# A hybrid attention stage in chunks of 128 tokens instead of 64, with the second gate's products among the heads

## The diff under test

- Chunks of 128 tokens. Scores are four diagonals of 128x128 and four squares of 64x64 below them; each has its own reference point for the exponents. A head has three state matmuls of 256 columns in one group, 14 output matmuls of 128x128, and one mean matmul on the sum of both squares, which DVE adds.
- Order of the products: b_v in both halves first, with the four decay matmuls between them, then b_k, b_q and two b_r per head, then all b_gb, then all b_out_gla. Each attention piece stands between two products; those of the last head between the b_gb.
- DVE does GpSimd's part (`differences`, `weigh`). GpSimd keeps the constants, which it makes after bdown1.
- The division of the logs by 16 goes into the scale of the exponentials; the DVE instruction at L2233 is gone.
- The norm reads the outputs from PSUM. Each head's result is split in the loop (`result_high` on ACT, `result_low` on DVE) instead of after it.

```diff
+    plan += tm("b_v", range(2))
     for h in range(4):
         plan += fm("b_k", [h]) + fm("b_q", [h]) + fm("b_r", [2 * h, 2 * h + 1])
+    plan += fm("b_gb", range(8)) + fm("b_out_gla", range(8))
...
+            token_products(5, "b_v", 0)
             for h in range(4):
+                out = open_bank(S, "gla_decay", h)
...
+            token_products(5, "b_v", 1)
+            GU, GO = Ring(range(3)), Ring([7, 3])
...
+            def gla_scores(h):
+                out = open_bank(S, "gla_scores", h)
+                w.wait_ge(*gla_vec("weighed", h))
+                for c in range(4):
+                    cs = slice(c * P, (c + 1) * P)
+                    e.matmul(out[:, cs], gla_e[:, 0, cs], gla_e[:, 1, cs], start=True, stop=True)
+                for c in range(4):
+                    keys, queries = slice(c * P, c * P + 64), slice(c * P + 64, (c + 1) * P)
+                    m = e.matmul(out[0:64, queries], gla_e[:, 2, keys], gla_e[:, 2, queries], start=True, stop=True)
...
+                outs = [open_bank(S, "gla_states", h, i) for i in range(2)]
+                w.wait_ge(*gla_act("kst", h))
...
+            for h in range(4):
+                gla_product("b_k", h)
+                if h >= 2:
+                    gla_mean_of_squares(h - 2)
+                if h >= 1:
+                    gla_scores(h - 1)
+                gla_product("b_q", h)
+                if h >= 1:
+                    gla_states(h - 1)
+                gla_product("b_r", 2 * h)
+                if h >= 1:
+                    gla_output(h - 1)
+                gla_product("b_r", 2 * h + 1)
+
+            gla_product("b_gb", 0)
+            gla_mean_of_squares(2)
+            gla_scores(3)
+            gla_product("b_gb", 1)
+            gla_states(3)
+            gla_product("b_gb", 2)
+            gla_output(3)
+            for i in (3, 4):
+                gla_product("b_gb", i)
+            gla_mean_of_squares(3)
+            for i in (5, 6, 7):
+                gla_product("b_gb", i)
             for i in range(8):
+                products(5, [("b_out_gla", i)], rows(g_hi, g_lo), lambda k: gla_vec("split", k))
...
+            for h in range(4):
+                take()
+                if h >= 2:
+                    inverse_rms_of(h - 2)
+                key_queries(h, 0)
                 if h >= 1:
+                    keys_copy(h - 1)
+                take()
+                exponentials(h)
+                key_queries(h, 1)
...
-                e.tensor_scalar(t, t, 1.0 / 16.0, None, ALU.mult).then_inc(gla.vec.up("log", h), 1)
...
+                e.tensor_tensor(q_to, blocks, blocks[:, :, 31:32].to_broadcast([P, 8, 64]), ALU.subtract).then_inc(gla_vec.up("diagonal", h), 1)
+                e.tensor_tensor(square_, spans, spans[:, :, 63:64].to_broadcast([P, 4, P]), ALU.subtract).then_inc(gla_vec.up("square", h), 1)
+                e.tensor_tensor(ks, spans[:, :, P - 1:P].to_broadcast([P, 4, P]), spans, ALU.subtract).then_inc(gla_vec.up("ks_diff", h), 1)
...
+            def weigh(h):
+                kq = gla_kq[:, :, :]
+                w.wait_ge(*gla_act("diagonal", h))
+                w.wait_ge(*gla_act("k", h))
+                w.wait_ge(*gla_act("q", h))
+                e.tensor_tensor(gla_e[:, 0:2, :], gla_e[:, 0:2, :], kq, ALU.mult).then_inc(gla_vec.up("weigh_diagonal", h), 1)
+                w.wait_ge(*gla_act("qi", h))
+                inter = gla_e[:, 3:6, :][:, 0:2 + h % 2:1 + h % 2, :]
+                e.tensor_tensor(inter, inter, kq, ALU.mult).then_inc(gla_vec.up("weigh_inter", h), 1)
...
+            for h in range(4):
+                take()
+                differences(h)
+                if h >= 1:
+                    mask_scores(h - 1)
+                if h >= 2:
+                    norm_and_gate(h - 2)
+                take()
+                if h >= 1:
+                    state_chain(h - 1)
+                weigh(h)
+                take()
+                if h >= 2:
+                    result_low(h - 2)
+                gla_gate(2 * h)
```

More of the change, by code:

```diff
@@ L686, in states @@
[L686 to L694, removed]
-                        to = outs[c % 2][:, (c - c0) // 2 * dv:(c - c0) // 2 * dv + dv]
-                        m = e.matmul(to, s.kst[half, c // 2, :], v[half, c // 2, v0:v0 + dv], start=True, stop=True)
-                    m.then_inc(filled.up(s.tag, "states", h, c0), 1)
@@ L1072, in tensor_program @@
+            gla_mean_of_squares(2)
[9 more added lines that the diff above has]
+                gla_product("b_gb", i)
             for i in range(8):
-                products(5, [("b_gb", i)])
-                products(5, [("b_out_gla", i)], rows(g_hi, g_lo), lambda k: gla.vec("split", k))
@@ new lines, in gla_squares, with gla_gate @@
+            def gla_squares(h):
+                for d in range(2):
+                    w.wait_ge(*filled("gla_o", h, d))
+                    if h >= 1:
+                        w.wait_ge(*filled("gla_mean", h - 1))
+                        w.wait_ge(*gla_vec("scaled", 2 * h - 1))
+                    e.activation(gla_sq[d], bank("gla_o", h, d), ACT.Square).then_inc(gla_act.up("square", h, d), 1)
+            def gla_gate(r):
+                w.wait_ge(*filled("b_r", r))
+                w.wait_ge(*(gla_vec("split", r - 4) if r >= 4 else gla_vec("sum", r)))
+                e.activation(gla_r[r % 4], bank("b_r", r), ACT.Sigmoid).then_inc(gla_act.up("r", r), 1)
@@ L2279, in vector_program @@
-            w.wait_ge(*gla.vec("gated", 7))
-            for i in range(8):
-                w.wait_ge(*gla.act("split", i))
-                e.tensor_tensor(g_lo[:, i, :], gla_o[:, i, :], g_hi[:, i, :].bitcast(F32), ALU.subtract).then_inc(gla.vec.up("split", i), 1)
+            w.wait_ge(*gla_pool("mask"))
+            e.tensor_copy(gla_mask[:, :], gla_sc[:, :, :].rearrange("p c t -> p (c t)")).then_inc(gla_vec.up("mask"), 1)
+            for i in range(5):
+                take()
+            for h in range(4):
+                w.wait_ge(*filled("gla_decay", h))
+                e.tensor_scalar(gla_b[h], bank("gla_decay", h), col("gate_b", h), None, ALU.add).then_inc(gla_vec.up("z", h), 1)
+                emptied["gla_decay", h] = gla_vec("z", h)
@@ new lines, in vector_program @@
+            w.wait_ge(*gla_pool("const"))
+            for h in range(4):
+                t, zb = gla_r[h], gla_b[h]
+                w.wait_ge(*gla_act("lnz", h))
+                e.scalar_tensor_tensor(out=t, in0=zb, scalar=0.0, in1=t, op0=ALU.min, op1=ALU.subtract).then_inc(gla_vec.up("log", h), 1)
+                w.wait_ge(*gla_vec("log", h))
+                e.tensor_tensor_scan(zb, gla_reset[:, :], t, 0.0, ALU.mult, ALU.add).then_inc(gla_vec.up("sum", h), 1)
+            for i in range(4):
+                take()
```

652 lines of the change are left out of this document (253 added, 399 removed).

## What the kernel has to compute

```python
CHUNK = 64
def gla_chunked(q, k, v, log_a):              # 4 heads, keys of 128, values of 256
    qc = to_chunks(q) * (GLA_DK ** -0.5)
    kc, vc, gc = to_chunks(k), to_chunks(v), to_chunks(log_a)
    b = jnp.cumsum(gc, axis=3)
    b_last = b[:, :, :, -1:]
    b_ref = b[:, :, :, CHUNK // 2 - 1:CHUNK // 2]
    q_ref, k_ref = qc * jnp.exp(b - b_ref), kc * jnp.exp(b_ref - b)
    scores = jnp.where(causal, jnp.einsum('bhnid,bhnjd->bhnij', q_ref, k_ref), 0.0)
    o_intra = jnp.einsum('bhnij,bhnjv->bhniv', scores, vc)
    q_inter = q_ref * jnp.exp(b_ref)
    k_state = kc * jnp.exp(b_last - b)
    kv = jnp.einsum('bhncd,bhncv->nbhdv', k_state, vc)
    # states: state = state * exp(b_last) + kv, over the chunks; o_inter = q_inter @ state before the chunk
    return o_intra + o_inter

def hybrid_mixer(h, ...):
    z = h @ w_in                              # cb, cc, cu, q, k, v, g_lr, r, ga, gb
    y_conv = (cb * causal_short_conv(cc * cu, conv_w)) @ w_out_conv
    log_a = log_sigmoid(g_lr @ gate_w_up + gate_b) / 16
    o = gla_chunked(q, k, v, log_a)
    ...
```

## The kernel as it stood

| | |
|---|---|
| time of three runs | 2819.99, 2820.86 and 2821.61 us |
| the profiled execution | 2821.42 us |
| its span | 2819.7 us, the rest lies around it |
| TensorE busy | 2726.5 us, 97% |
| VectorE, ScalarE, GpSimd busy | 51%, 37%, 7% |
| stage, from b_glr's end to b_o | 303.44 us |

### Its profile

The page is one execution under the profiler, slowest core; times in us unless marked ns, Lnnn a source line. Parts: engine busy times, 40 slices in busy tenths (PEclk is TensorE's granted clock), DMA queues, the critical chain, the costliest instruction groups (busy, mean ns, idle before and its releaser), DMA issues.

```text
span 2819.7 us, 32073 instructions
## 1 busy us (share of the span) xinstructions
PE 2726.5 (97%) x13040; PEld 2201.4 (78%) x13040; DVE 1444.1 (51%) x2164; ACT 1035.6 (37%) x1598; POOL 202.6 (7%) x180
## 2 busy tenths in 40 slices
PE   7999899999999999999999999989999989999998
PEld 5887788888776667888888888878877768888887
DVE  6687577764455554655444544244334344544432
ACT  3676422222356563323333223222234432332321
POOL 0000100000004341000020000000001000100000
PEclk9999999999999999999999999999999979999999
DMA  7433255564310001232332333322222213223231
GB/s 279 135 120 105 75 177 174 173 209 126 101 53 16 23 8 60 83 104 91 103 92 90 98 97 97 98 80 92 98 75 90 68 38 98 90 90 104 89 103 56
DMA packets 78691, 278.87 MB, mean 99 GB/s; under 512 B 8576, under 2 KB 10944, under 8 KB 78160
## 3 DMA queue, kind: packets, MB, share of 16 engines
q1 hardware_dynamic: 78544, 276.82, 30.4%
HBM read 274.69 MB, written 2.10 MB: 98 GB/s over the span
## 4 chain that ended last, share of the span: by engine, by line
PE 92%; DVE 4%; ACT 3%; issue 1%; DMA 1%; SPq 1%; DVEq 0%; ACTq 0%
PE bank L545 26%; PE bank L546 25%; PE bank L547 25%; PE bank L946 3%; PE bank L613 1%; PE bank L615 1%; PE bank L614 1%; PE bank L927 1%; PE bank L909 1%; DVE w_lo L1621 1%; PE bank L953 1%; PE bank L488 1%; PE bank L751 1%; DMA raw<-in_hg_v 1%; PE bank L862 0%
## 5 line engine op out<-in xcount | busy, mean ns | idle before, releaser
L545 PE MATMUL bank<-h_hi,w_hi 128*128 128x512 f32 (+1 forms) x2224 | 869.0, 391 | 13.8 <-DVE h_lo L1723 6.8
L547 PE MATMUL bank<-h_hi,w_lo 128*128 128x512 f32 (+1 forms) x2224 | 860.4, 387 | 0.0
L546 PE MATMUL bank<-h_lo,w_hi 128*128 128x512 f32 (+1 forms) x2224 | 860.3, 387 | 0.0
L1621 DVE TENSOR_TENSOR w_lo<-raw,w_hi 128x1024 fp32r<-128x1024 f32 (+2 forms) x430 | 523.6, 1232 | 493.7 <-ACT w_hi L1092 493.5
L1092 ACT ACTIVATE w_hi<-raw 128x1024 fp32r<-128x1024 f32 (+2 forms) x430 | 434.9, 1032 | 408.8 <-PE bank L547 351.2
L545 PEld LDWEIGHTS bank<-h_hi,w_hi 128*128 128x128 f32 x2224 | 420.4, 189 | 102.4 <-DVE h_lo L1723 9.6
L547 PEld LDWEIGHTS bank<-h_hi,w_lo 128*128 128x128 f32 x2224 | 420.0, 189 | 85.6
L546 PEld LDWEIGHTS bank<-h_lo,w_hi 128*128 128x128 f32 x2224 | 420.5, 189 | 83.1 <-issue 0.7
L545 PE MATMUL bank<-mid_hi,w_hi 128*128 128x512 f32 (+1 forms) x770 | 290.3, 377 | 0.0
L546 PE MATMUL bank<-mid_lo,w_hi 128*128 128x512 f32 (+1 forms) x770 | 289.4, 376 | 0.0
L547 PE MATMUL bank<-mid_hi,w_lo 128*128 128x512 f32 (+1 forms) x770 | 289.4, 376 | 0.0
(11 more groups left out here) (341 smaller groups left out, 3042.1 us busy)
## 6 DMA issues: line engine op xcount, KB each, us to landing
raw<-in_up SPq DMA_DIRECT2D x88, 512.0 KB, 3.6
raw<-in_bup SPq DMA_DIRECT2D x88, 512.0 KB, 3.5
raw<-in_ada SPq DMA_DIRECT2D x80, 512.0 KB, 4.4
raw<-in_down SPq DMA_DIRECT2D x32, 512.0 KB, 3.8
raw<-in_bdown SPq DMA_DIRECT2D x32, 512.0 KB, 3.6
raw<-in_b_conv SPq DMA_DIRECT2D x24, 512.0 KB, 3.4
staged<-in_ada SPq DMA_DIRECT2D x16, 512.0 KB, 13.6
raw<-in_down SPq DMA_DIRECT2D x16, 384.0 KB, 3.4
```

The source lines that it names most:

```text
L545: e.matmul(out[:, tokens], hi[:, ws], x_hi, start=first and i == 0, stop=False)
L546: e.matmul(out[:, tokens], hi[:, ws], x_lo, start=False, stop=False)
L547: m = e.matmul(out[:, tokens], lo[:, ws], x_hi, start=False, stop=last and i == nk - 1)
L1621: e.tensor_tensor(w_lo[q % SPLIT_SLOTS][:, 0:n], source[:, 0:n], hi.bitcast(F32), ALU.subtract).then_inc(weights_lo.up(q), 1)
```

## Expected

TensorE was taken to bound the kernel; products, decays, attention pieces, breaks and a start dip summed to 253.8 us of stage against 303.4, 49.7 less, giving 2771.2 us, range 2766 to 2787.

## On the chip

Run time went down by 1.7%.

The changed kernel takes 2771.07 us, the median of 4 runs (2770.59 to 2775.74), against 2820.43 for the kernel before: a ratio of 0.9828 (95% interval 0.9816 to 0.9839), 49.4 us less. The forecast was 2771.2. A second set of runs gave 2771.03.

A forecast was written before the change was run, and what follows sets the result against it.

The forecast's parts named there:

- The sum: Changed stage, b_glr's end to b_o: TensorE's issued work priced by single trace rows, 253.8 us against 303.4.
- pieces: Attention matmuls of the four heads: 6.9 us per head, 27.6 in all, with ends of 24 and 29.
- breaks: Slower start of the product behind each attention piece: 13 at 0.14 us, 1.8 us.
- a dip of 1.8 us: Slow TensorE stretch behind the decay matmuls at the stage's start, expected to stay and cost 1.8 us.
- the wait for g_lr: Wait of 0.68 us before the decays, to be hidden by 21.8 us of b_v products.
- The last unit of b_v: In b_v's second half, DVE's w_lo expected about 19.4 us after the decays began, needed at 19.9; costed at nothing.
- the rival of a late start: b_v's last unit waits 1 to 2 us, with another dip of 1.8: 2774.5 us; chance 0.10.
- Covers: In the heads, products between pieces hide ACT's and DVE's answers; DVE's 18.1 us per head fits TensorE's 29.1.
- The clock rival: Each attention piece in the heads drops the clock to 1.2 GHz, costing 27.6 us twice: 2798.8 us; chance 0.05.
- The slower rival: DVE becomes the bound in the heads, 46.7 us per head instead of 29.1: 2841.6 us; chance 0.03.

The follow-up runs named there:

- outputs_twice: The changed kernel with the 14 output matmuls of each head made twice over; 2784.1 us against 2771.1.
- dve_plus8: The changed kernel with 8 more multiplies of 128x512 on DVE in every head, result unread; 2771.96 us.
- pool_weighs: The changed kernel with GpSimd again multiplying keys and queries into the two tiles between chunks, two 128x512 products per head; 2771.9 us.
- decays_first: The changed kernel with the four decay matmuls right behind b_glr, ahead of both halves of b_v, as before; 2773.89 us.
- keys_late: The changed kernel with ACT's copy of the transposed keys moved behind the exponentials, queries and next weight half, heads 0 to 2; 2781.9 us.
- last_bare: The changed kernel with the pieces of the last head in a row and all eight b_gb behind them, as before; 2782.75 us.
- dve_plus24: The changed kernel with 24 more multiplies of 128x512 on DVE in every head, result unread; 2801.16 us.
- two_bare: The changed kernel with the pieces of the last head and of head 1 each in a row, the order of the kernel before; 2789.35 us.

## Afterwards

### Why the prediction was right

- **The bound.** TensorE paces the stage: shown by outputs_twice from above, and by dve_plus8 and pool_weighs, where other engines did more and the stage stayed at 253.90.
- **The sum.** 253.8 was worked out, 253.9 is measured. By its terms: b_v, decays and the start 48.9 against 48.5 (2095.28 to 2143.82); products in the heads, pieces and breaks 160.0 against 160.6 (2143.82 to 2304.37); b_out_gla 44.9 against 44.8. That the first of these came so near is partly luck: a dip of 1.8 us stood in it that did not come, and in its place there were 1.0 us from b_glr's end to the first b_v and 0.4 more for the two halves and the decays. In the heads errors below 1 us cancelled. Squares were put at 0.45 and took 0.61, more than by number (0.28) or by columns (0.49); the outputs 2.92 and 3.04, the states 1.25 and 1.11.
- **The start, where a step failed.** The prediction kept the dip of 1.8 us behind the decays and held that the wait for g_lr would be covered. Neither is so. The first b_v needs the bank that held b_glr's result, and ACT empties it with the same copy to g_lr: a wait of 0.9 us that has only changed its place. And the decays among products lowered no clock: the second half of b_v ran at 1.00. decays_first shows that the dip comes back with the wait and the decays one behind the other.
- **The last unit of b_v**, thought half a microsecond from late, caused no wait; the rival of a late start did not happen. By the prediction's own figures (20.1 + 1.2 - 4 x 0.43) the unit comes at 19.6 and not 19.4, 0.3 us ahead. Measured, DVE started it 17.6 us behind the start of the decays (2135.90), and it was done about 1.3 us before TensorE asked:

```profile
2135.90 3.47 DVE L1605 TENSOR_TENSOR w_lo<-raw,w_hi 128x1024 fp32r<-128x1024 f32 x3
```

- **Covers.** 17.48 us of DVE per head against 18.1 worked out. The margins at keys' copy and state chain are 3.8 us; keys_late used up one of them, and its idle time is what the arithmetic says. One wait went for a reason that the prediction does not have: 1.5 of the 3.1 us ahead of L706 are a head's second outputs waiting for ACT to copy the first (L706 <- ACT gla_o). The kernel before sends both through one bank in turn, not through two as is said above; the change gives them two (`GO` in its diff).
- **Rivals.** The clock rival is out: 1.00 in the stage, with a ring of three banks and pieces of 0.4 to 3 us among products; where idle time was put back (last_bare, keys_late, dve_plus24) the clock fell behind some of the waits. This agrees with the Trainium skill (TensorE: Matmul & The Clock Gate, "A second HAM failure mode: psum-queue depth-cycling"), which tells of a TensorE that idles for short times between its groups of matmuls, often enough that its clock swings between the two levels. That section does not speak against short groups by themselves, as the prediction read it. The slower rival needed DVE past its period; dve_plus24 put it there and paid 30 us, still 19 us faster than before.

**Where the 49.5 us of the stage went.** Idle time fell by 22.4 (23.3 to 0.9) and busy time by 27.1 (280.17 to 253.02). Of the busy time about 10 is smaller pieces: at the full clock a head of the kernel before has 9.5 us of them, by the starts in its trace (scores and transposes 1.0, states 2.0, outputs 4.7, mean 1.8), against 7.0. The rest, 17 us, is what the half clock cost; it is a difference, not measured by itself. How much of the gain is the order was measured for the last head in the kernel before (12.3 us) and for the last head and head 1 together in the change (18.3); what head 1 has of this is open, since last_bare has two prices. That leaves some 31 us for the chunks and for all else that was changed, which no run parts.

### What to carry to other kernels

Where one engine paces a stage, rebuild the stage as the sum of what that engine issues, with prices from a stage of the same shape in the same trace, then check each cover as a time of arrival against a time of need: the margins told what keys_late and dve_plus8 would do. A wait on the pacing engine costs more than its length, here 1.4 to 2 times in the profiles of two_bare, dve_plus24, keys_late and last_bare, so independent products belong between dependent pieces. When work is moved, look at every queue that it passes, a DMA's wait in SyncE's and the split of the last result too: two of the runs lost or halved their gain there.

### What was not expected of the hardware

The same wait does not always lower the clock. Behind three equal waits of 2.21 us in keys_late the clock fell twice and stayed once; behind 2.26 us it fell in last_bare (0.67) and in neither head of two_bare (1.00); behind 3.03 us in two_bare the outputs were at the half clock at once in one head and 1.4 us later in the other. The change, with a wait of 0.9 us and full products behind it, kept 1.00, while decays_first, with 0.7 us and then 3.6 us of matmuls on 16 rows, was at the 1.2 GHz level until 2104. What decides it is left open by these runs. It shows in the times too: last_bare, where waits are left, has two runs near 2779.6 us and two, at a lower clock, near 2785.8, while three of the four of the change lie within 0.9 us.
